# Reordered loads and first blocks, dummy products in the first pause, and compressed scores and two pairs of keys inside the last projection of a decoder layer

## The diff under test

- Loads: the small vectors are issued ahead of the blocks kw and q; the four late small loads go after fq instead of after cv1.
- First block: tile 1's rows are normalized and turned later, inside the first projection; the two first accumulators are other banks; the low products go chunk by chunk over both tiles, so `chunk_used` rises from the first chunk on; ScalarE splits kw before it empties the first banks; VectorE makes its five low chunks of kw before the head means; GpSimd starts its low chunks only when `hT_lo` is whole, and two inverts stand after its kw chunks.
- Six dummy products of 128 columns after tile 0 is turned.
- The last projection (fv, tile 1) has the compressed scores before chunk 2 and two pairs of keys turned before chunk 5; both stood ahead of it. `keep_unit(7)` stands after the maximum of the compressed scores.

```diff
-        PROJ = [banks[0], banks[1], banks[2], banks[3]] + [banks[0], banks[1]] * 4
+        PROJ = [bank67[:, 0, :], bank67[:, 1, :], banks[2], banks[3]] + [banks[0], banks[1]] * 4
...
-            load("kw", BLOCKS[1][1])
...
+            load("kw", BLOCKS[1][1])
+            load("q", BLOCKS[2][1])
...
-                if name == "cv1":
+                if name == "fq":
                     load_late()
...
+            pool.wait_ge(hT_lo_made, 4)
             for j in LOW_BY_GPSIMD:
                 b, k = j // KD, j % KD
-                if 1 <= b < len(SPLIT) and k == 0:
+                if 2 <= b < len(SPLIT) and k == 0:
                     invert()
                 keep_low(pool, nc.gpsimd, j, lo_made)
                 if 1 <= b < len(SPLIT) and k == 4:
-                    if b == 5:
+                    if b in (1, 5):
                         invert()
                     invert()
...
+            next_high(0)
             for i in range(12):
                 b, t, ps = i // 2, i % 2, PROJ[i]
-                if t == 1 and b < 5:
...
+                if t == 1 and 0 < b < 5:
+                    next_high(b)
...
+            row_mean(0)
+            norm_row_tile(0)
+            row_mean(1)
...
-            keep_low_tile(0)
+            keep_low_tile(0, (0,))
+            norm_row_tile(1)
+            keep_low_tile(0, (1,))
             keep_hT_tile(R_GA, [PJ[0], PJ[1], S[0], S[1]], 0, 1)
             keep_low_tile(1)
             keep_low_chunks(0)
+            keep_low_chunks(1, (1, 3, 5, 6, 7))
...
             head_mean(0, G)
-            keep_low_chunks(1, (1,))
             head_scale(0, 256, G, ks_tok[:, 0])
-            keep_low_chunks(1, (3, 5, 6, 7))
...
-            keep_unit(7)
-
             dve.wait_ge(cs_done, 1)
...
             nc.vector.tensor_tensor(c3, c3, col(csum, NC), ALU.subtract).then_inc(cs_max, 1)
+            keep_unit(7)
             dve.wait_ge(cs_exp, 1)
...
+            turn_tile(0)
+            for _ in range(6):
+                mm(TB[1][:, 0:P], ident[:, :], ident[:, :], start=True, stop=True)
...
                     for k in range(KD):
+                        if k in between:
+                            between[k]()
...
                 for t in range(NT):
                     for k in range(KD):
+                        if (t, k) == (0, 4):
+                            turn_tile(1)
...
-                for t in range(NT):
-                    for k in range(KD):
-                        pe.wait_ge(*low_of(k))
+                for k in range(KD):
+                    pe.wait_ge(*low_of(k))
+                    for t in range(NT):
                         last = mm(PROJ[t][:, :], hT_hi[:, k, P * t:P * t + P], w_lo[:, k, :], start=False, stop=(k == KD - 1))
-                        if t == 1 and k < KD - 1:
-                            last.then_inc(chunk_used, 1)
-                    last.then_inc(proj_done, 1)
+                        if k == KD - 1:
+                            last.then_inc(proj_done, 1)
+                    if k < KD - 1:
+                        last.then_inc(chunk_used, 1)
...
-            turn_heads(6)
-            turn_heads(7)
-            pe.wait_ge(ck_ready, 1)
...
-            project(11, "fv", 512)
+            project(11, "fv", 512, {2: compressed_scores, 5: turn_keys})
```

More of the change, by code:

```diff
@@ L516, in _ @@
                         sp.wait_ge(*user)
-                if name not in ("kv", "kw"):
+                if name not in ("kv", "kw", "q"):
                     load(name, pieces)
-                if name == "cv1":
+                if name == "fq":
                     load_late()
@@ L698, in keep_unit_a, with next_high @@
                 ins.then_inc(kept_a, 1)
+            def next_high(b):
+                for k in range(KD):
+                    if k < KD - 1:
+                        act.wait_ge(chunk_used, (KD - 1) * b + k + 1)
+                    else:
+                        act.wait_ge(proj_done, 2 * b + 2)
+                    keep_high(KD * (b + 1) + k)
+            next_high(0)
             for i in range(12):
                 b, t, ps = i // 2, i % 2, PROJ[i]
-                if t == 1 and b < 5:
-                    for k in range(KD):
[L704 to L708, removed]
+                if t == 1 and 0 < b < 5:
+                    next_high(b)
                 if i == 11:
@@ L853, in _, with row_mean, norm_row_tile, keep_hT_tile @@
             n_inv = [0]
-            def inv_rms(dst, src, width):
-                nc.vector.tensor_scalar(dst, src, 1.0 / width, EPS, ALU.mult, ALU.add).then_inc(mean_made, 1)
+            def row_mean(t):
+                dve.wait_ge(squared, t + 1)
+                nc.vector.tensor_scalar(rr[:, t:t + 1], ss[:, t:t + 1], 1.0 / D, EPS, ALU.mult, ALU.add).then_inc(mean_made, 1)
+            def norm_row_tile(t):
                 n_inv[0] += 1
                 dve.wait_ge(inv_made, n_inv[0])
[L861 to L868, removed]
+                nc.vector.tensor_scalar(xn[:, t, :], x[:, t, :], rr[:, t:t + 1], None, ALU.mult).then_inc(xn_made, 1)
+            def keep_hT_tile(gain_col, bank_list, base, t, js=(0, 1)):
+                for j in js:
                     dve.wait_ge(xn_turned, base + 2 * t + j + 1)
@@ L872, in keep_hT_tile @@
                                             col(vcol[:, gain_col + 4 * j:gain_col + 4 * j + 4], P), ALU.mult).then_inc(hT_made, 1)
-            for t in range(NT):
-                dve.wait_ge(squared, t + 1)
-                norm_row_tile(t, xn_made)
+            row_mean(0)
+            norm_row_tile(0)
+            row_mean(1)
             dve.wait_ge(gain_turned, 1)
@@ L881, in _, with keep_low_tile @@
             keep_hT_tile(R_GA, [PJ[0], PJ[1], S[0], S[1]], 0, 0)
-            def keep_low_tile(t):
+            def keep_low_tile(t, js=(0, 1)):
                 q = slice(P * t, P * t + P)
-                for j in range(2):
+                for j in js:
                     ks = slice(4 * j, 4 * j + 4)
@@ L1376, in _, with turn_tile, project @@
             nc.tensor.transpose(TB[0][:, 0:KD], vrow[0:KD, :], ident[0:KD, 0:KD]).then_inc(gain_turned, 1)
-            for t in range(NT):
+            def turn_tile(t):
                 pe.wait_ge(xn_made, t + 1)
                 turn_rows(xn, t, [PJ[0], PJ[1], S[0], S[1]])
-            def project(i, name, n):
+            turn_tile(0)
+            for _ in range(6):
+                mm(TB[1][:, 0:P], ident[:, :], ident[:, :], start=True, stop=True)
+            def project(i, name, n, between={}):
                 ps, t = PROJ[i], i % 2
@@ L1505, in _, with compressed_scores, turn_keys @@
             mm(S[1][:, 0:P], spread[:, :], vc16, start=True, stop=True).then_inc(ck_turned, 1)
-            pe.wait_ge(proj_read_v, 8)
-            pe.wait_ge(f_placed, 1)
-            turn_heads(6)
-            turn_heads(7)
-            pe.wait_ge(ck_ready, 1)
[L1511 to L1518, removed]
-            project(11, "fv", 512)
+            def compressed_scores():
+                pe.wait_ge(ck_ready, 1)
+                pe.wait_ge(kept_a, 2)
+                pe.wait_ge(kept_v, 2)
+                for t in range(NT):
+                    for i in range(4):
+                        for u in range(G):
+                            c0 = 64 * t + NC * i
+                            last = mm(S[u][:, c0:c0 + NC], qT[rows_of(u), i, P * t:P * t + P], kcT[rows_of(u), :], start=True, stop=True)
+                last.then_inc(cs_done, 1)
+            def turn_keys():
+                pe.wait_ge(proj_read_v, 8)
+                pe.wait_ge(f_placed, 1)
+                turn_heads(6)
+                turn_heads(7)
+            project(11, "fv", 512, {2: compressed_scores, 5: turn_keys})
             pe.wait_ge(proj_read_v, 10)
```

## The program it belongs to

```python
def hybrid_layer(x, ...):
    h = rms_norm(x, g_attn)
    proj = h @ w_in                     # (256, 1024) @ (1024, 4896), all float32
    ...
    k_c = rms_norm(compress(kv_n[:, :, 0], ...), kn_cmp)   # 15 compressed blocks
    v_c = compress(kv_n[:, :, 1], ...)
    ...
    o_nsa = nsa_mixer(...)              # compressed, selected and window branches
    o_fox = fox_mixer(...)              # forgetting attention, 8 heads of 64
    merge = jax.nn.sigmoid(merge_logit + b_merge).reshape(B, T, 2, D_MODEL)
    y = merge[:, :, 0] * (o_nsa @ w_up_nsa) + merge[:, :, 1] * (o_fox @ w_up_fox)
    x = x + y @ w_out
    x = x + moe_ffn(rms_norm(x, g_mlp), ...)   # top 4 of 32 experts, D_FF 1024
    return x
```

## The kernel as it stood

| | before |
|---|---|
| time, median of 3 | 1149.94 us (1147.03 to 1150.97) |
| the profiled execution, its own time | 1151.67 us |
| span of its profile | 1149.9 us |
| TensorE busy | 1098.1 us, 95% of the span |
| VectorE, ScalarE, GpSimd busy | 404.2, 173.8, 115.6 us |
| bytes moved, mean rate | 438.88 MB, 382 GB/s |
| mean granted TensorE clock | 0.994 |

### Profiler output for the unedited kernel

One profiled execution on the slowest core, in us unless ns is written; L12 is line 12 of the kernel. 1 busy time (PEld: TensorE's weight loads), 2 busy tenths in 40 slices (PEclk: granted clock), 3 DMA queues, 4 the chain that ended last, 5 costly groups with the idle time before them and its releaser, 6 DMA issues.

```text
span 1149.9 us, 14611 instructions
## 1 busy us (share of the span) xinstructions
PE 1098.1 (95%) x5754; PEld 519.2 (45%) x5754; DVE 404.2 (35%) x940; ACT 173.8 (15%) x364; POOL 115.6 (10%) x106
## 2 busy tenths in 40 slices
PE   7999999999999999999999999999999999999998
PEld 6878889854333433333333333333333333333323
DVE  5772675643322332222322222222222222222223
ACT  5453665410000000000000000000000000000000
POOL 5565446200000000000000000000000000000000
PEclk9998999999999999999999999999999999999999
DMA  8963840999999999999999999999999999999996
GB/s 275 321 204 113 293 147 9 387 400 428 427 427 428 428 427 427 429 429 429 429 429 429 429 429 429 427 429 429 428 428 427 429 428 427 428 429 427 428 427 276
DMA packets 49516, 438.88 MB, mean 382 GB/s; under 512 B 6626, under 2 KB 12838, under 8 KB 24646
## 3 DMA queue, kind: packets, MB, share of 16 engines
q1 hardware_dynamic: 49430, 438.23, 91.8%
q10 hardware_dynamic: 48, 0.13, 0.1%
HBM read 437.30 MB, written 1.05 MB: 381 GB/s over the span
## 4 chain that ended last, share of the span: by engine, by line
PE 60%; DMA 34%; DVE 3%; POOL 1%; ACT 1%; issue 1%; DVEq 0%; SPq 0%
PE bank L1744 35%; DMA ring<-in_w_e_up_dram 21%; DMA ring<-in_w_e_gate_dram 12%; PE bank L1722 3%; PE bank L1763 3%; PE bank L1738 2%; PE bank L1533 1%; PE bank L1534 1%; PE bank L1535 1%; DVE w_lo L387 1%; PE bank L1783 1%; POOL small L602 1%; PE bank L1620 1%; PE bank L1579 1%; PE bank L1621 1%; PE bank L1622 1%
## 5 line engine op out<-in xcount | busy, mean ns | idle before, releaser
L1744 PE MATMUL bank<-ring,heads 128*64 128x512 f32 x3008 | 678.4, 598 | 18.0 <-DMA ring<-in_w_e_gate_dram 16.8
L1744 PEld LDWEIGHTS bank<-ring,heads 128*64 128x64 f32 x3008 | 204.4, 137 | 425.9 <-issue 380.4
L1275 DVE TENSOR_SCALAR heads<-bank 128x512 f32<-128x512 f32 x32 | 22.1, 692 | 307.2 <-PE bank L1744 307.2
L1328 DVE TENSOR_TENSOR x<-x,bank 128x512 f32<-128x512 f32 x124 | 79.8, 684 | 133.7 <-PE bank L1763 133.7
L387 POOL TENSOR_TENSOR w_lo<-ring,w_hi 128x512 fp32r<-128x512 f32 (+2 forms) x54 | 92.5, 1735 | 59.5 <-ACT w_hi L660 59.0
L817 ACT ACTIVATE work<-bank 128x256 f32<-128x256 f32 x32 | 12.3, 384 | 498.7 <-PE bank L1776 498.7
L1763 PE MATMUL bank<-heads,work 64*128 64x512 f32 x248 | 72.2, 641 | 0.0
L1722 PE MATMUL bank<-work,xn 128*128 128x128 f32 x512 | 62.3, 275 | 0.3 <-DVE work L1221 0.3
L660 ACT ACTIVATE w_hi<-ring 128x512 fp32r<-128x512 f32 (+2 forms) x84 | 58.2, 731 | 28.0 <-PE bank L1402 11.8
L1722 PEld LDWEIGHTS bank<-work,xn 128*128 128x128 f32 x512 | 59.6, 192 | 0.5 <-DVE work L1221 0.5
L1303 DVE COPY heads<-bank 128x512 f32<-128x512 f32 x31 | 21.4, 692 | 83.7 <-PE bank L1783 83.7
(11 more groups left out here) (306 smaller groups left out, 936.1 us busy)
## 6 DMA issues: line engine op xcount, KB each, us to landing
ring<-in_w_e_up_dram SPq DMA_DIRECT2D x63, 2048.0 KB, 32.5
ring<-in_w_e_down_dram SPq DMA_DIRECT2D x63, 2048.0 KB, 32.2
ring<-in_w_e_gate_dram SPq DMA_DIRECT2D x62, 2048.0 KB, 31.0
ring<-in_w_in_dram SPq DMA_DIRECT2D x8, 2048.0 KB, 8.2
spare<-in_w_e_gate_dram SPq DMA_DIRECT2D x2, 2048.0 KB, 15.7
ring<-in_w_out_dram SPq DMA_DIRECT2D x2, 2048.0 KB, 7.9
ring<-in_w_in_dram SPq DMA_DIRECT2D x2, 1024.0 KB, 8.8
ring<-in_w_ck_dram SPq DMA_DIRECT2D x1, 2048.0 KB, 13.1
```

Of the source, the lines that this page charges most:

```text
L1275: nc.vector.tensor_scalar(e_g, banks[1][:, :], LIMIT, None, ALU.min).then_inc(g_made, 1)
L1328: ins = nc.vector.tensor_tensor(x[:, t, 512 * h:512 * h + 512], x[:, t, 512 * h:512 * h + 512], bank67[:, j % 2, :], ALU.add)
L1744: last = mm(bank[C * half:C * half + C, :], lhs(kk), w[:, k, 512 * half:512 * half + 512], start=(kk == 0 and m == "down"), stop=(kk == KD ...
```

## On the chip

The kernel needs nearly the same time, 0.24% less.

The changed kernel takes 1147.38 us, median of 20 runs (1145.93 to 1149.54), against 1150.20 us before, median of 20 (1147.03 to 1154.07). The ratio is 0.9976, 95% interval 0.9968 to 0.9984: 2.8 us faster, between 1.8 and 3.7. The forecast was 7.5 us. The profiled execution of the kernel after has a span of 1145.7 us.

A forecast was written before the change was run, and what follows sets the result against it. The prediction took the DMA-bound experts' stage as fixed, starting when the output projection frees the ring, so front savings arrive whole: 4 us (first blocks) + 3.5 us (last projection) = 7.5 us; 1149.9 - 7.5 = 1142.4 us, range 1137.5 to 1147.0 us.

The forecast's parts named there:

- both terms of the sum: First blocks, 4 us less, and last projection with its scores and pause, 3.5 us less; together 7.5 us.
- The experts' stage runs on the DMA engines, and what the front saves arrives whole: Experts' stage, DMA 0.99 busy at 422 GB/s: gets no shorter; whatever the front saves arrives whole at the end.
- 3.5 to 5 us less in the first blocks, I count 4: First blocks, 20.10 to 31.67 us: kw's earlier splitting and low parts and fewer pauses save 3.5 to 5 us, counted 4.
- VectorE to be nearly full in the blocks behind: Blocks behind the first: TensorE mostly back to back, VectorE nearly full too, so 4 us counted from 3.5 to 5.
- The low clock of the first pause: First blocks, 28 to 32 us: granted clock falls to 0.72 of full; counted within the 3.5 to 5 us gain.
- GpSimd's first low chunks wait for the whole of the low input: First blocks: with kw and q behind some seventeen small loads, might make kw late, losing 8 us instead of gaining 4.
- Removing the low clock is worth 2.5 us, the scores and the pause another 1 us, together 3.5 us: Last projection: 24 products from 8.2 to 5.7 us; 32 scores, taking 2.5 us, and their pause give 1 us.
- The strongest way to the other side: First blocks: kw comes so late that they lose 8 us, ending at 1154.4 us; held unlikely, chance of slower 0.04.

## Looking back

### Why the prediction was wrong

**Main cause.** The change was worth 2.8 us (1.8 to 3.7) where 7.5 us was forecast, because both terms of the sum were too large. The first blocks gave 1.8 us in the traces and not 4, held by the landing of a later block's weights (fk). The last projection gave 1.5 us on average and not 3.5, because its whole worth is a low clock that differs from one execution to the next, and one trace was taken for the rule. 1.8 + 1.5 = 3.3 us is within the measured interval. Each part timed alone gave 1.0 us (-0.1 to 2.3) for the loads and first blocks and 1.6 us (0.3 to 3.0) for the last projection, together 2.6 us.

**"The experts' stage runs on the DMA engines, and what the front saves arrives whole": held, from the experts' first product on.** In eight traces of six kernels, with that product at 233.5 to 239.3 us, the end came 910.25 to 910.78 us later. With dummy products added ahead of the experts, which put back 5.0 us, it was 910.46 us.

**"3.5 to 5 us less in the first blocks, I count 4": the step that failed first.** The mechanism was seen rightly: the second tile of kw starts 2.3 us earlier, the compression 2.9 us earlier, and the clock stays full there. What the prediction missed is the next gate, the weights of fk. Taken from the start of their splitting on ScalarE, they landed at 45.54, 47.67 and 46.89 us in three traces with the old loads and first blocks, at 43.03 to 44.05 us in four with the new ones (in two of these four the profile names TensorE as what ended ScalarE's wait, so the weights may have been there a little earlier). The first product of fk started at 50.75, 51.09 and 50.18 us against 49.08, 48.50, 49.00 and 48.75 us in four traces with the new ones: 50.67 - 48.83 = 1.8 us on average. In the four new traces TensorE waits 1.2 us there; in the first trace of before it ran from 32 us to fk without a pause, so the gate did not show. The prediction took VectorE to be nearly full in the blocks behind; it was busy 13.3 of the 16 us from 36 to 52 us in that trace and was not what TensorE waited for. The low clock of the first pause (around 30 us, ahead of the second tile of kw), which the prediction counted in, can be worth nothing in the end: in a second trace of the kernel before it was absent, the compression began 1.9 us earlier, and fk still 0.3 us later, as its weights landed 2.1 us later than in the first.

**"GpSimd's first low chunks wait for the whole of the low input": named as a danger, for the wrong victim.** The prediction feared that kw would come late. It did not: ScalarE began to split it at 21.50 us, once TensorE had used the first chunk of kv. The wait delays the last low chunk of kv, so the compression weights, which load into that slot, are issued at 23.73 us in place of 19.57 us, and fk queues behind them. With that one wait taken out the kernel took 1146.07 us, 4.1 us under before (3.0 to 5.3), and its first product of fk came, in one trace, at 47.30 us, 3.4 us ahead of the three old traces' mean. So at fk most of the expected 4 us was to be had, and this line of the change took back about half of the 3.4 us.

**"Removing the low clock is worth 2.5 us, the scores and the pause another 1 us, together 3.5 us": mis-sized.** The stretch from the turning of the compressed keys to that of the probabilities took 10.45 us in the old order where the clock stayed full, and 10.47 to 10.49 us in the new one: moving the scores and keys into the projection shortens nothing by itself. In the old order it took 13.59, 12.02, 12.00 and 10.45 us in four traces; in the new order it stayed at 10.5 us in four of four. The mean saving is 12.0 - 10.5 = 1.5 us. The change there timed alone gave 1.6 us (0.3 to 3.0). The prediction read its term off the trace with the longest low stretch, from an execution of 1151.67 us, 1.7 us above the median of 1149.94 us on the page before. Even that trace holds only 13.6 - 10.5 = 3.1 us: the 2.5 us for the projection's clock fit it, but the scores take 1.96 us at full clock against 2.52 us, so that they and their pause give back 0.6 us and not 1 us.

The Trainium skill (TensorE: Matmul & The Clock Gate, "What's actually happening") says that the chip judges TensorE's activity on a window that runs free of the kernel's start, so that the number of slow products at the start of one and the same kernel varies from run to run. The traces agree as far as the variation goes, and show it in the middle of a kernel: 13.59 and 12.02 us in two executions of the kernel before, 10.45 and 12.00 us in two with the new loads and the old order. That such a window is the cause, no run here shows.

**The strongest way to the other side**, kw late and 1154.4 us: did not happen. The second tile of kw started at 28.61 to 29.35 us in the five traces with the new loads, at 30.44 to 31.71 us in the three with the old.

**What stays open.** Why the clock falls behind the scores in the old order and not in the new one was not isolated. In the old order nearly 4 us of turnings, a wait and 32 products of 16 columns stand together; in the new one the scores have 512-column products on both sides. That is an argument, not a measurement. Three falls in four traces of the old order against none in four of the new are few. Nor were the loads, the order of the chunks and the six dummy products run apart from each other, so which of them brings the first blocks' gain is open. The fall around 226 us costs 1.04 us (36.44 against 35.40 us from the output projection to the experts) and came in five of eight traces, in old and new kernels alike (once in two traces of the kernel before); whether the change makes it more frequent is not known.

### What to carry to other kernels

When a stretch is made shorter, look for the next gate behind it, often a load queued behind another load, and ask what each moved wait does to the slot that the load needs. A low clock seen in one trace is a price times a frequency: set the profiled execution's own time against the median of all, and trace the kernel twice before such microseconds go into a sum. Where one execution of the old order happens to run at full clock, as here, its length against the new order's tells whether a reordering saves work or only clock.

### What the runs showed of the hardware

The granted clock fell to 0.50 at different places in executions of one and the same program: ahead of the experts, at about 30 to 33 us and 88 to 95 us in one trace of the kernel before, at about 52 to 55 us, 90 to 93 us and 230 to 233 us in the other. The kernel with 5.0 us of added dummy products, which had no low clock in its trace, also had the narrowest spread, 1151.0 to 1152.5 us in 11 runs, where the changed kernel with the old order around the last projection had 1146.2 to 1150.4 us in 11. A low clock in the experts' stage, 0.50 from 325 to 330 us in the changed kernel's trace, did not lengthen that stage: 910.43 us, against 910.46 us in the trace that had the full clock throughout. Subtractions of VectorE took 1.44 us each beside GpSimd's (5.77 us for four) and 0.62 us alone (2.49 us for four).
